# Modulation weights loaded in three places instead of one, and the first activations split by 256 tokens

**Profile.** The page is one execution under the profiler, slowest core; times in us unless marked ns, Lnnn a source line. Parts: engine busy times, 40 slices in busy tenths (PEclk is TensorE's granted clock), DMA queues, the critical chain, the costliest instruction groups (busy, mean ns, idle before and its releaser), DMA issues. The chain is left out here.

```text
span 1807.9 us, 24672 instructions
## 1 busy us (share of the span) xinstructions
PE 1471.4 (81%) x8761; PEld 1201.2 (66%) x8761; DVE 1078.5 (60%) x1476; ACT 720.2 (40%) x1250; POOL 585.2 (32%) x830
## 2 busy tenths in 40 slices
PE   3859999599763889999999999599964999999940
PEld 1448887588542778888988888345544787777730
DVE  1359888225272556555655565456634898888827
ACT  1241112111233445444544443122310887878724
POOL 0051111200115665556445530111100344343415
PEclk8879999799675899999999999899965999999975
DMA  9811110220233323323232221531141799999825
GB/s 366 326 47 47 35 35 12 70 73 0 102 141 74 74 57 71 71 59 71 60 70 59 60 52 31 193 131 58 53 175 68 267 373 375 366 355 344 342 97 218
DMA packets 203820, 247.63 MB, mean 137 GB/s; under 512 B 77780, under 2 KB 160568, under 8 KB 190904
## 3 DMA queue, kind: packets, MB, share of 16 engines
q1 hardware_dynamic: 192560, 224.47, 36.8%
q0 software_dynamic: 9664, 17.32, 2.6%
q10 hardware_dynamic: 1480, 4.31, 0.6%
HBM read 212.33 MB, written 51.55 MB: 146 GB/s over the span
## 5 line engine op out<-in xcount | busy, mean ns | idle before, releaser
L554 DVE SCALAR_TENSOR_TENSOR kvr<-zp,convw,kvr 128x1024 f32 (+1 forms) x96 | 140.5, 1464 | 12.7 <-DVE kvr L554 1.1
L472 PE MATMUL psZ<-hl,wh 128*128 128x512 f32 (+1 forms) x360 | 125.4, 348 | 0.0
L1671 PE MATMUL ps6Y<-wo,oT 128*128 128x512 f32 x256 | 114.3, 605 | 3.2 <-issue 2.1
L438 POOL TENSOR_TENSOR wl<-wr,wh 128x1024 fp32r<-128x1024 f32 x15 | 39.9, 2658 | 238.2 <-ACT wh L496 238.2
L627 PE MATMUL psA<-wa,hT 128*128 128x256 f32 x512 | 113.1, 385 | 2.8 <-DMA wa<-in_w_in 2.8
L627 PEld LDWEIGHTS psA<-wa,hT 128*128 128x128 f32 x512 | 98.8, 193 | 17.1 <-DMA wa<-in_w_in 3.2
L2145 PE MATMUL ps8G<-whi,hgTh 128*128 128x512 f32 x264 | 107.8, 408 | 0.9 <-DVE wgul L2251 0.9
L2147 PE MATMUL ps8G<-whi,hgTl 128*128 128x512 f32 x264 | 105.0, 398 | 0.0
L2146 PE MATMUL ps8G<-wgul,hgTh 128*128 128x512 f32 x264 | 104.8, 397 | 0.0
L2251 DVE TENSOR_TENSOR wgul<-wgu,whi 128x2048 fp32r<-128x2048 f32 x33 | 75.7, 2294 | 42.3 <-ACT whi L2198 42.3
L1250 DVE COPY_PREDICATED xl<-cst,ps5T 128x256 f32<-128x256 uint32 x120 | 52.9, 441 | 75.2 <-PE ps5T L1050 75.2
(11 more groups left out here) (348 smaller groups left out, 4110.7 us busy)
## 6 DMA issues: line engine op xcount, KB each, us to landing
wgu<-in_w_gate SPq DMA_DIRECT2D x33, 1024.0 KB, 7.4
wgu<-in_w_up SPq DMA_DIRECT2D x33, 1024.0 KB, 16.1
wd<-in_w_down SPq DMA_DIRECT2D x33, 1024.0 KB, 16.9
wm<-in_w_mod SPq DMA_DIRECT2D x12, 2048.0 KB, 15.3
scratch_low<-lTe SPq DMA_DIRECT2D x40, 256.0 KB, 2.3
lTa<-scratch_low SPq DMA_DIRECT2D x40, 256.0 KB, 2.9
yp<-scratch_ypair SPq DMA_DIRECT2D x16, 512.0 KB, 11.0
wr<-in_w_in SPq DMA_DIRECT2D x15, 512.0 KB, 4.0
```

The source lines that it names most:

```text
L472: pe.matmul(psZ[b][:, q, at:at + n], wh[b][:, k, :], lo, start=False, stop=False)
L554: ins = dve.scalar_tensor_tensor(out=og, in0=src, scalar=w, in1=og, op0=ALU.mult, op1=ALU.add)
L1671: last = pe.matmul(psY[:, n, :], oT[t % 2][:, k, :], wo[:, k, n * 512:(n + 1) * 512], start=(k == 0), stop=(k == KT - 1))
```

**Old kernel.**

| | us |
|---|---|
| median of 3 runs | 1812.41 (1807.71 to 1813.6) |
| the profiled execution, its own time | 1809.7 |
| span of the profile | 1807.9 |
| TensorE busy in it | 1471.4 (81%) |
| VectorE busy | 1078.5 (60%) |
| ScalarE busy | 720.2 (40%) |
| GpSimd busy | 585.2 (32%) |

**Task.**

```python
def adaln(cond, w_mod, b_mod, n_chunks):
    m = jax.nn.silu(cond) @ w_mod[:, : n_chunks * D_MODEL] + b_mod[: n_chunks * D_MODEL]
    return jnp.split(m, n_chunks, axis=-1)

shift1, scale1, gate1, shift2, scale2, gate2 = adaln(c[:, None, :], w_mod[layer], b_mod[layer], 6)
cshift1, cscale1 = adaln(c_ctx, w_mod[layer], b_mod[layer], 2)
h_ctx = modulate(rms_norm(ctx, g_pre1[layer]), cshift1, cscale1)
states = context_states(h_ctx, p)
h = modulate(rms_norm(x, g_pre1[layer]), shift1, scale1)
y, _ = token_mixer(h, p, GRID_W, states)          # z = h @ w_in first (w_in is 1024 x 2944)
x = x + gate1 * rms_norm(y, g_post1[layer])
h = modulate(rms_norm(x, g_pre2[layer]), shift2, scale2)
x = x + gate2 * rms_norm(hier_moe(h, p), g_post2[layer])   # top-1 group, top-2 experts of 32
```

**Patch.**

`w_mod` is now taken in three parts. Seven blocks of 512 columns stay in the first block of the program, and the scale and shift for hT are formed after four of them; the token loads move one place ahead. The next twelve pieces of 128 columns, gate2 not among them, are loaded beside the weights of the input projection, and TensorE multiplies each after one of the first twelve tiles: eight products with the weights as the stationary operand (`wq`) and one moving column. The last 1024 columns (gate2) are loaded in the routing block as two transfers of 2 MB (`wg`) between those of the experts; 64 such products, two VectorE operations, eight ScalarE ones and two row products form g2row there, so the output projection's block spreads three vectors and not four. In the input projection the high and low parts of the activations are made in five pieces of 256 tokens and not in three (512, 512, 256); the first weight tile's high part is made after the first piece, and its low part moves from GpSimd to VectorE.

```diff
-        NM = 6 * D // 512
-        wmod = a["w_mod"][0].rearrange("(p k) n -> p k n", k=KT)
+        NM = NEARLY
...
-                if n in (1, 2, 3):
-                    tokens(*parts[n - 1], s_x[n - 1])
+                if n < 3:
+                    tokens(*parts[n], s_x[n])
...
-            for n in range(NM):
+            modulation(0)
+            modulation(1)
+            turn_row(0)
+            pe.wait_ge(s_rows, 12 * 16)
+            for z, m in enumerate((80, 108, 40)):
+                last = pe.transpose(psV[:, z, 0:m], rows[0:m, z, :], ident[0:m, 0:m])
+            last.then_inc(s_vt, 1)
+            for t in range(0, 3):
+                turn(t)
+            modulation(2)
+            turn_row(1)
+            for t in range(3, 6):
+                turn(t)
+            modulation(3)
+            turn_row(2)
+            turn_row(3)
+            for t in range(6, TT):
+                turn(t)
+            for n in range(4, NM):
                 modulation(n)
-                if n:
-                    turn_row(n - 1)
-                if n >= 3:
-                    turn(n - 3)
-                if n == 6:
-                    pe.wait_ge(s_rows, 12 * 16)
-                    for z, m in enumerate((80, 108, 40)):
-                        last = pe.transpose(psV[:, z, 0:m], rows[0:m, z, :], ident[0:m, 0:m])
-                    last.then_inc(s_vt, 1)
-            turn_row(NM - 1)
-            turn(TT - 1)
+                turn_row(n)
...
-            for n in range(NM):
+            def row(n):
                 dve.wait_ge(s_mm, n + 1)
                 if n >= 2:
                     dve.wait_ge(s_mt, n - 1)
                 dve.tensor_copy(mrow[n % 2][:, :], psW[n % 2][:, :]).then_inc(s_mrow, 1)
-                if n == 2:
-                    norm(0)
-                    norm(1)
-                if n >= 3:
-                    out(n - 3)
-                    if n - 1 < TT:
-                        norm(n - 1)
-                if n == 7:
-                    dve.wait_ge(s_vt, 1)
-                    ch.link(dve.tensor_copy(vec1[:, :], psV[:, 0, 0:80]))
-                    ch.link(dve.tensor_copy(convw[:, :, :].rearrange("p a b -> p (a b)"), psV[:, 1, 0:108]))
-                    ch.link(dve.tensor_copy(vec3[:, :], psV[:, 2, 0:40]))
-            dve.wait_ge(s_mt, NM)
+
+            row(0)
+            row(1)
+            dve.wait_ge(s_vt, 1)
+            ch.link(dve.tensor_copy(vec1[:, :], psV[:, 0, 0:80]))
+            ch.link(dve.tensor_copy(convw[:, :, :].rearrange("p a b -> p (a b)"), psV[:, 1, 0:108]))
+            ch.link(dve.tensor_copy(vec3[:, :], psV[:, 2, 0:40]))
+            norm(0)
+            norm(1)
+            for t in range(0, 2):
+                out(t)
+                norm(t + 2)
+            row(2)
+            for t in range(2, 6):
+                out(t)
+                norm(t + 2)
+            row(3)
+            dve.wait_ge(s_mt, 4)
             for z in range(2):
-                ch.link(dve.tensor_tensor(mod[:, :, z], psM[:, :, z], vec1[:, 0:48], ALU.add))
+                last = dve.tensor_tensor(mod[:, 0:GT1, z], psM[:, 0:GT1, z], vec1[:, 0:GT1], ALU.add)
+                ch.link(last)
             for z in range(2):
                 last = dve.scalar_tensor_tensor(out=g1[:, :, z], in0=mod[:, SC1:SC1 + KT, z], scalar=1.0,
                                                 in1=vec1[:, 48:56], op0=ALU.add, op1=ALU.mult)
                 ch.link(last)
             dve.tensor_copy(eps[:, 3:4], eps[:, 0:1]).then_inc(s_mod, 1)
-            out(TT - 1)
+            for t in range(6, TT):
+                out(t)
+                if t + 2 < TT:
+                    norm(t + 2)
+            row(4)
             dve.wait_ge(s_evV, TT)
             for k in range(KT // 2, KT):
                 for z, cols in ((1, slice(0, CTX)), (0, slice(CTX, NTOK))):
                     dve.tensor_scalar(hT[:, k, cols], hT[:, k, cols], g1[:, k, z:z + 1],
                                       mod[:, SH1 + k, z:z + 1], ALU.mult, ALU.add)
+                if k == KT // 2:
+                    row(5)
+            row(6)
+            dve.wait_ge(s_mt, NM)
+            dve.tensor_tensor(mod[:, GT1:4 * NM, 0], psM[:, GT1:4 * NM, 0], vec1[:, GT1:4 * NM], ALU.add)
...
+        wq = [nc.alloc_sbuf_tensor_at(f"wq{i}", [P, KT, P], F32, offset=la_at + i * KT * P * 4)
+              for i in range(2)]
+        psQ = pb(c2, "psQ2", [P, 12, 1])
+        s_wq = [sem(c2, f"s_wq{i}") for i in range(2)]
+        s_pq = sem(c2, "s_pq")
...
+        heads = ((0, 256), (256, 256), (512, 256), (768, 256), (1024, 256))
...
+            def load_both(i, first):
+                load(i, first)
+                for b in range(2):
+                    f = 2 * i + b
+                    if not first:
+                        sp.wait_ge(s_pq, f - 1)
+                    sp.dma_start(wq[b][:, :, :], wmod[:, :, bass.ds((4 * NEARLY + f) * P, P)]).then_inc(s_wq[b], 16)
+
+            passes(sp, 6, load_both)
+            load(6, False)
...
-            low(0, 0, True)
-            for q, (n0, n) in enumerate(parts):
+            for q, (n0, n) in enumerate(heads):
...
+            def piece(i, b):
+
+                f = 2 * i + b
+                pe.wait_ge(s_wq[b], 16 * (i + 1))
+                for k in range(KT):
+                    last = pe.matmul(psQ[:, bass.ds(f, 1), 0], wq[b][:, k, :], cs[:, 0, k:k + 1],
+                                     start=(k == 0), stop=(k == KT - 1))
+                last.then_inc(s_pq, 1)
...
+                early = first and b == 0
+                for q, (n0, n) in enumerate(heads if early else cols):
                     at = n0 % 512
-                    if first and b == 0:
+                    if early:
                         pe.wait_ge(s_hlv, q + 1)
                         pe.wait_ge(s_hlg, q + 1)
+                        q = n0 // 512
...
+                piece(i, 0)
                 tile(i, 1, first)
+                piece(i, 1)
...
-            high(0, 0, True)
-            for n0, n in parts:
+            for q, (n0, n) in enumerate(heads):
+                if q == 1:
+                    high(0, 0, True)
...
-            for q, (n0, n) in enumerate(parts):
+            for q, (n0, n) in enumerate(heads):
+                if q == 1:
+                    dve.wait_ge(s_wh, 1)
+                    dve.tensor_tensor(wl[0][:, :, :], wr[0][:, :, :], wh[0][:, :, :].bitcast(F32),
+                                      ALU.subtract).then_inc(s_wl, 1)
...
+            dve.wait_ge(s_pq, 12)
+            dve.tensor_tensor(mod[:, 4 * NEARLY:GT2, 0], psQ[:, :, 0], vec1[:, 4 * NEARLY:GT2], ALU.add)
...
-        dst = (g1row, r2row, s2row, g2row)[n // 2]
+        dst = (g1row, r2row, s2row)[n // 2]
...
+        if b < 2:
+            sp.dma_start(wg[:, b, :, :], wmod[:, :, GT2 * P + 512 * b:GT2 * P + 512 * (b + 1)]).then_inc(s_wg, 16)
...
+    act.wait_ge(s_gc, 2)
+    for k in range(KT):
+        act.activation(diag[:, k, :], ident, ACT.Copy, scale=g2c[:, k:k + 1]).then_inc(s_gd, 1)
+    act.wait_ge(s_gr, 1)
+    act.activation(g2row[:, :], psB[:, :, :].rearrange("p a b -> p (a b)"), ACT.Copy)
...
+    pe.wait_ge(s_wg, 32)
+    for m in range(KT):
+        for k in range(KT):
+            last = pe.matmul(psM[:, m:m + 1], wg[:, m // 4, k, (m % 4) * P:(m % 4 + 1) * P], cs[:, 0, k:k + 1],
+                             start=(k == 0), stop=(k == KT - 1))
+    last.then_inc(s_gm, 1)
...
+    pe.wait_ge(s_gd, KT)
+    for n in range(2):
+        last = pe.matmul(psB[:, n, :], ones, diag[:, 4 * n:4 * n + 4, :].rearrange("p a b -> p (a b)"),
+                         start=True, stop=True)
+    last.then_inc(s_gr, 1)
...
+        if n == TL:
+            dve.wait_ge(s_gm, 1)
+            dve.tensor_tensor(g2c[:, :], psM[:, :], vec1[:, GT2:GT2 + KT], ALU.add).then_inc(s_gc, 1)
+            dve.wait_ge(s_gc, 1)
+            dve.tensor_tensor(g2c[:, :], g2c[:, :], vec1[:, 72:80], ALU.mult).then_inc(s_gc, 1)
```

More of the change, by code:

```diff
@@ L173, in program @@
         eps = sb(top, "eps", [P, 4])
+        cs = sb(top, "cs", [P, 2, KT])
+        wmod = a["w_mod"][0].rearrange("(p k) n -> p k n", k=KT)
         SH1, SC1, GT1, SH2, SC2, GT2 = (i * KT for i in range(6))
+        NEARLY = 7
         vt_at = -(-nc.sbuf_base // 32) * 32
@@ L182, in program @@
             kvr = sb(mixer, "kvr", [P, 12, NTOK])
+            la_at = -(-nc.sbuf_base // 32) * 32
             la = sb(mixer, "la", [P, NTOK])
@@ L193, in program @@
                     cc = sb(c1, "cc", [P, 2, KT])
-                    cs = sb(c1, "cs", [P, 2, KT])
                     rows = sb(c1, "rows", [P, 3, P])
@@ L423, in load @@
                                 sp.dma_start(wr[b][:, :, :], win[:, :, bass.ds(f * P, P)]).then_inc(s_wr[b], 16)
-                        passes(sp, 7, load)
+                        def load_both(i, first):
[7 more added lines that the diff above has]
+                        load(6, False)
                         sp.wait_ge(s_wl, NF - 2)
@@ L448, in _ @@
```

(24 more changed lines are left out.)

**Forecast.** The prediction took loads to bound the first block and TensorE to be busy throughout the projection. Its terms, -36 - 7 + 20 + 18 - 2 = -7 us, gave 1805 us, 1793 to 1819 in 8 of 10 cases.

**After the run.** The kernel needs nearly the same time, 0.46% less.

The changed kernel takes 1804.98 us (median of six runs, 1800.59 to 1806.77) against 1812.55 us for the kernel before (six runs, 1807.71 to 1817.60). The ratio is 0.9954, with a 95% interval of 0.9934 to 0.9974: faster by 0.46%. The profiled execution took 1806.1 us, its span is 1803.9 us. A second set of runs of the same two kernels gave 1803.64 against 1814.02 us, ratio 0.9946 (0.9930 to 0.9962).

A forecast was written before the change was run, and what follows sets the result against it.

The forecast's parts named there:

- The first block: First block, bound by its loads: five weight blocks fewer and earlier scale and shift end it near 63 us, 36 earlier.
- The split of the activations by 256 tokens: Input projection's start: splitting by 256 and moving one subtraction from GpSimd to VectorE gives back an estimated 7 us.
- The twelve pieces in the projection: Input projection, TensorE: a piece costs some 1.8 us, twelve cost 22; a little hides in the last four tiles, leaving 20.
- gate2 in routing: Routing: 64 products, 128 weight loads, take 28 us at half clock; list products behind them start near 1394, 18 us lost.
- Two row halves fewer in the output projection: Output projection: two row halves fewer give back 2 us.

**Why the prediction was right, and where its terms were off.**

The forecast was 1805 us, with 1793 to 1819 as its range; the kernel takes 1804.98 us, 0.46% less than before. The main cause: the first block, bound by its loads, became 35.9 us shorter, and of that 14 to 16 us went to the products that now stand between the tiles of the input projection, and 19 to 20 us to those ahead of the list products in routing; the finer split and two row halves fewer added 8 us of gain.

- **The first block, forecast 36 us shorter: right in sum.** Its end moved from 99.96 to 64.06 us. With all twelve weight blocks put back into it and the new order kept, it ended at 94.5 us: 30.5 us belong to the 10.5 MB fewer and 5.4 us to scaling the activations while loads still come in. The forecast had put 27 us on the bytes, by the rate of the transfers, and so 9 on the order; part of the difference is the clock: the last block's product took 3.59 us at a granted clock of 0.50 with twelve blocks, and 1.90 us at 1.00 with seven.
- **The split of the activations by 256 tokens, forecast 7 us: right for the start, too high for what it brings.** The first product of the projection did come 7.9 us sooner after the block before, and since the forecast took this gain as kept to the end, that is the step that failed in it. With the split by 512 put back alone, the kernel took 1807.19 us, 2.2 to 3.6 us more, and not 7 or 8: the projection's last product moved by 5.7 us only, for the tiles took 2.1 us longer once they began.
- **The twelve pieces in the projection, forecast 20 us: mis-sized.** A piece holds up the next tile by 1.71 us, twelve by 20.5 us, as forecast before anything hides. But with the pieces gone and all else as after the change, the projection was 14.1 us shorter, and between two kernels that both split the activations by 512 it was 218.6 us with the pieces and 203.6 without (the kernel before): 15.0 us. TensorE had waited 4.0 us for low weight parts before the change and waited 0.7 us after it, so 3.3 us of the pieces went into a wait; and in the second half of the projection its mean clock had been 0.98 before and was 1.00 after, which is 1.8 us of 90.3. That leaves 15.4 us, an estimate, as the projection of one and the same code took 220.7 to 222.3 us in four traces. The forecast looked for the hiding in the last four tiles and put it at 2 us. Leaving out seven products of eight gave 16.0 us back in the projection with every transfer still in place, so it is the products that cost, and not the loads from memory.
- **gate2 in routing, forecast 18 us: right in kind, 1 to 2 us small.** The list products came 75.4 us (74.4 in a second trace) after the output projection's last product instead of 55.5. The forecast let the 64 products start when the ranks were done; they waited 3.2 us more (2.2 in the second trace) for their 4 MB of weights. This wait and 27.4 us of products, less the 10.5 us in which VectorE works on the list products' operands anyway, make the 20 us. With one product of eight left and all transfers kept, the distance was 55.6 us and the kernel took 1784.19 us: the transfers alone cost nothing, as their wait then hides behind VectorE, and with all products in place they cost the wait.
- **Two row halves fewer in the output projection, forecast 2 us: 2.4 us.**

The terms as measured, -35.9, -7.9, +17.1, -2.4 and +18.9 to +20.0, make -9.1 to -10.2 us, all against the one trace of the kernel before; the forecast sum was -7. The times gave -7.6 and -10.4 us in two sets of runs. The errors were small and partly offset each other: the pieces were put 5 us too high, the split 1 to 5 us too high, and routing 1 to 2 us too low. That the single number came out at 1805 is partly luck; the signs and sizes of the two largest terms, the first block and gate2, were not.

What both costs have in common is the form of the product. With 128 weight columns held and one column moving, a product is two loads of 128 columns. In the projection, at a granted clock of 1.00 (2.4 GHz), sixteen held up the next tile by 1.71 us, 0.107 us each; in routing, at 0.50 (1.2 GHz), 128 took 27.38 us, 0.214 each. The Trainium skill, "TensorE: Matmul & The Clock Gate", section "LDWEIGHTS (loading the stationary operand)", says that a load's time goes with its columns and not with the rows of the contraction, as the columns over 1.2 GHz, which is 107 ns for 128. The trace agrees at the full clock, where loads follow each other at 0.107 us; at the half clock they followed at twice that, and the measurement decides. With the weights moving instead, 512 columns at a time past two held columns, gate2 took TensorE 8.1 us in place of 27.5, and the kernel took 1784.98 us, 18.7 to 20.0 us less than the change as made in two sets of its runs. An estimated 3 to 4 us of it are the clock, which rose during this form only: priced at half clock throughout it came to 11 to 12 us. In the projection this form was not tried.

**What to carry to other kernels.**

Moving loads from memory out of a stage that they bound gives their time back in full (30.5 us here for 10.5 MB, which are 27 us at the block's 386 GB/s), but price the arithmetic again in its new place and form: the modulation's products were hidden under their loads in the first block, and cost 14 to 20 us each time they stood in TensorE's queue ahead of work that others waited for. For a product with a vector, try to hold the vector and move the matrix; here, holding 128 matrix columns for one moving column cost 27.5 us where the other form cost 8.1. When a stage gains little, follow landmarks through both traces: what an early start gives at its first product (7.8 us) is not what reaches its last (5.7 us).

**What the runs showed of the hardware that was not expected.**

- **TensorE at work all the time stayed at half clock.** During gate2's 128 loads and one-column products it was busy for 27.4 us without a gap, and the granted clock was 0.50 (1.2 GHz) in each of three windows over them. With the same weights moving in 512 columns, the clock was 0.50 from 1344 to 1348 us and 0.77 on average over the next 4 us, and the small products behind took 1.95 us for sixteen, the rate of the full clock. That gave 3 to 4 us more than was expected of this form.
- **The same work falls on either clock from one execution to the next.** In two traces of the same kernel the end of the scan took 16.4 us at a granted clock of 0.98 in one and 20.3 us at 0.64 in the other, and the whole stretch between gating and output projection, which the change doesn't touch, took 811.7 and 819.3 us. A difference of 8 us between two traces was as large as the effect of the whole change; the runs' medians and a second trace were needed to tell them apart.
